# Hybrid block kernel: first x loaded alone, four weight blocks cast in the second phase, and the matmul stages of a phase put in another order

## Chip, cores and metric

The kernel runs on all 8 NeuronCores of one Trainium2 chip. Every core runs the same program on its own 4 of the 32 sequences. The metric is the device time in microseconds (us) of the slowest core.

## The reference, cut to what matters

One layer over x (32 x 2048 x 1024), with a per-layer embedding p (256 wide):

```python
h = rms_norm(x, g_pre)
u, v, z_a, q, f, inp, z_b, a_a, a_b = split(h @ w_in)            # nine products, 1024 columns each
y_a = (spatial_gating(gelu(u), gelu(v)) * silu(z_a)) @ w_branch_a  # layer norm of v, causal mix in chunks of 128
forget = lb + (1 - lb) * sigmoid(f)
o   = hgrn2(silu(q) * 128**-0.5, 1 - forget, log(forget), inp)     # gated linear attention, 8 heads of 128
y_b = (rms_norm(o, g) * silu(z_b)) @ w_branch_b
merged = sigmoid(a_a) * y_a + sigmoid(a_b) * y_b
x = x + rms_norm(merged @ w_out, g_post)
e = p @ w_ple
x = x + rms_norm(e * sigmoid(x @ w_ple_gate + b), g_ple)
```

## The kernel before, in words

A core works through 16 tiles of 512 tokens, one tile to a phase g (0 to 15). The second half of a tile's work is done a phase late: phase g runs the products of h for tile g ("cur"), and branch b, the output product and the gate product for tile z = g - 1 ("prv"). A 17th pass holds only the late half of the last tile. Each product with a 1024 x 1024 matrix is two weight blocks of 512 columns, and a tile of 128 x 512 outputs is eight matmuls into one PSUM bank. So a product is 8 such tiles, 4 to a block.

The engines have no planner: each runs a list written out by hand, in strict order, and meets the others at semaphores.

- **TensorE** (line 350 on), in a phase: Q, F, WB of z (branch b), INP, WO of z (output), U with the transposes of x1 between, V, WG of z (gate; each tile has a bias matmul and a PL tile with p), ZA, then AA with one `spatial` tile behind each AA tile and the transposes `tr_h` of the next x, WA, and last the scores with ZB and AB. Outside the scores the six banks are taken in rotation (`next_pb`), so a tile waits (`free`) until the bank used six tiles earlier is evacuated.
- **ScalarE** evacuates most tiles through an activation (`ev_F`, `ev_INP`), takes squares for the norms (`x_sq`, `wo_sq`, line 656), and the Ln and Exp of the forget gate (`f_ln`, `f_exp`).
- **VectorE** in a phase: for j = 0 to 7 the scan `f_scan`, `f_mid` and the products of key and query, with two `ev_WB` in each of the first four; `wo_ms`, `wo_x1`; the statistics and the norm of V; `wg_e` and `wg_n`, which evacuate PL and scale the gated term; the eight products with ZA (line 987); `x_ms` and two `x_scale` of the next x; then `ev_sp`, which evacuates the spatial tiles (line 994), with the other two `x_scale` between.
- **GpSimd (POOL)** in a phase: `merge`, the state, the reciprocal roots of all norms (`rsqrt`, line 1048), the add of the gated term into X1 (line 1159), `load_p`, and `x_rsqrt` of the next x. The gated term has two buffers: `wg_e` of part tb waits until the add of part tb - 2 is done.
- **SyncE (SP)** issues nearly all transfers: `load_weights` fills a ring of three weight slots in the order `stream`, each once the block three places earlier has been used; `load_x`, `load_res`, `store_y`.

The weights come in float32. In phase 0 the first 20 blocks of the stream are read with a cast to bf16 by GpSimd transfers (`cast_weights`) into the ring, and stored as bf16 in HBM (`store_cast`). The other six (WB, WO, WG) are staged: loaded as float32 into X1 (`load_stage`), converted on ScalarE (`convert`), and stored (`store_stage`). From phase 1 on every block is loaded as bf16.

## Time and profile before

| | |
|---|---|
| runs | 3633.46 us median of 3 (3632.31 to 3863.37) |
| the profiled execution | 3640.27 us, span of its slowest core (core 3) 3638.7 us |
| spans of the 8 cores | 3619.7 to 3638.7 us |
| TensorE busy | 3355.8 us, 92% |
| VectorE, ScalarE, GpSimd busy | 1778.4 us (49%), 1739.8 us (48%), 935.6 us (26%) |
| HBM | read 548.57 MB, written 60.82 MB by a core |

Busy shares are means over the whole span. The rows further down are of core 3; times in them are microseconds from the start of the span unless marked ns.

### The profile page before, as it was taken

What the parts mean: (1) busy time and instruction counts of PE and PEld (TensorE: products, weight loads), DVE (VectorE), ACT (ScalarE), POOL (GpSimd) and SP (SyncE); (2) the same over time, 40 slices, a digit from 0 to 9 for tenths busy, and PEclk for the clock granted to TensorE, in tenths of its full rate; (3) what the DMA queues carried; (4) which work ended last, traced back from release to release, by engine and by line L of the source; (5) the groups of instructions that cost most, each with busy time, mean ns of one, the idle gap of its engine ahead of it and who ended that gap; (6) DMA issues with size and microseconds to landing.
All of it is one profiled execution on the core that took longest, in us unless ns stands there. A gap on an engine that the chain in (4) does not pass through costs nothing.

```text
span 3638.7 us, 57916 instructions; the slowest of 8 cores (3619.7 to 3638.7 us)
## 1 busy us (share of the span) xinstructions
PE 3355.8 (92%) x18433; PEld 1594.3 (44%) x18433; DVE 1778.4 (49%) x2955; ACT 1739.8 (48%) x2905; POOL 935.6 (26%) x697
## 2 busy tenths in 40 slices
PE   4559999999999999999999999999999999999996
PEld 1224454444544444454444445444454544445442
DVE  2223655555365544536554464555536455553643
ACT  2424545445454544545455454544545454554532
POOL 0002322233222213322222232222222222232323
PEclk9879999999999999999999999999999999999998
DMA  8997444445344444434444443444544444454351
GB/s 202 240 219 201 150 153 161 167 152 182 126 170 154 160 168 155 166 135 163 165 162 167 161 157 137 162 159 157 188 151 152 142 162 166 157 182 147 121 177 69
DMA packets 97922, 588.00 MB, mean 162 GB/s; under 512 B 10582, under 2 KB 14806, under 8 KB 40284
## 3 DMA queue, kind: packets, MB, share of 16 engines
q1 hardware_dynamic: 90396, 559.13, 43.2%
q0 software_dynamic: 7232, 25.17, 4.9%
q8 instruction: 158, 2.59, 0.3%
q14 instruction: 136, 1.11, 0.1%
HBM read 548.57 MB, written 60.82 MB: 167 GB/s over the span
## 4 chain that ended last, share of the span: by engine, by line
PE 60%; DVE 15%; DMA 9%; issue 7%; POOL 5%; ACT 3%; DVEq 1%; SPq 0%; ACTq 0%; POOLq 0%
PE ps_PB L266 33%; PE ps_PB L276 16%; DMA s_wslot<-wsc 4%; POOL s_X L1159 3%; DVE s_cm L746 3%; PE ps_PB L408 3%; PE ps_TB L284 3%; DMA s_X<-wblk 2%; DVE s_bQ L959 2%; DVE s_bKF L777 2%; DVE s_gvt L880 2%; DVE s_wt L788 1%; ACT s_junk L656 1%; POOL s_stat L1048 1%; DMA s_S<-x 1%
## 5 line engine op out<-in xcount | busy, mean ns | idle before, releaser
L266 PE MATMUL ps_PB<-s_HB,s_wslot 128*128 128x512 bf16 x7168 | 1602.0, 380 | 86.3 <-ACT s_bZT L479 38.7
L266 PEld LDWEIGHTS ps_PB<-s_HB,s_wslot 128*128 128x128 bf16 x7168 | 690.1, 98 | 886.4 <-issue 107.2
L276 PE MATMUL ps_PB<-s_wslot,s_HB 128*128 128x512 bf16 x3072 | 711.2, 389 | 96.5 <-DVE s_wt L788 58.4
L276 PEld LDWEIGHTS ps_PB<-s_wslot,s_HB 128*128 128x128 bf16 x3072 | 299.8, 100 | 471.5 <-issue 155.0
L1048 POOL TENSOR_TENSOR s_stat<-s_stat,s_neghalf 128x1 f32<-128x1 f32 (+2 forms) x272 | 249.1, 916 | 717.5 <-DVE s_stat L839 321.8
L746 DVE TENSOR_TENSOR_SCAN s_cm<-s_rm,s_lf 128x512 f32<-128x512 f32 x128 | 155.5, 1215 | 522.8 <-ACT s_lf L519 522.7
L1072 POOL TENSOR_TENSOR s_bMA<-s_wt,s_bMA 128x512 bf16<-128x512 f32 x128 | 172.4, 1366 | 611.9 <-DVE s_wt L788 611.9
L1083 POOL TENSOR_TENSOR s_Sst<-s_Sst,s_el 128x1024 f32<-128x1024 f32 x60 | 119.3, 1989 | 688.1 <-DVE s_Sst L1022 572.2
L408 PE MATMUL ps_PB<-s_wslot,s_HB 128*128 128x512 bf16 x1024 | 243.6, 381 | 0.0
L266 PE MATMUL ps_PB<-s_bZT,s_wslot 128*128 128x512 bf16 x1024 | 231.3, 379 | 0.4 <-DVE s_bZT L886 0.4
L479 ACT ACTIVATE s_bZT<-ps_PB 128x512 bf16<-128x512 f32 x256 | 148.0, 602 | 164.1 <-PE ps_PB L266 162.5
L276 PE MATMUL ps_PB<-s_wslot,s_bMA 128*128 128x512 bf16 x1024 | 223.6, 379 | 2.5 <-POOL s_bMA L1072 2.5
L483 ACT COPY s_HB<-ps_TB 128x1024 bf16<-128x1024 bf16 x192 | 192.7, 1023 | 60.6 <-PE ps_TB L284 60.4
L1159 POOL TENSOR_TENSOR s_X<-s_gvt,s_X 128x1024 f32<-128x1024 f32 x64 | 151.0, 2360 | 222.4 <-DVE s_gvt L880 222.4
L828 DVE BATCH_NORM_STATS2 s_stat<-s_S 128x6 f32<-128x512 f32 x128 | 88.2, 692 | 244.4 <-ACT s_S L640 244.4
L527 ACT ACTIVATE s_feP<-s_cm 128x512 bf16<-128x512 f32 x128 | 80.6, 630 | 238.4 <-DVE s_cm L759 238.4
L1002 DVE SCALAR_TENSOR_TENSOR s_bMA<-s_bMA,ps_PB 128x512 bf16<-128x512 bf16 x128 | 88.0, 687 | 188.1 <-PE ps_PB L266 188.1
L1033 DVE TENSOR_TENSOR s_gvt<-ps_PB,s_bVS 128x512 f32<-128x512 f32 x128 | 82.5, 686 | 185.0 <-ACT s_wt L707 185.0
L479 ACT ACTIVATE s_bMA<-ps_PB 128x512 bf16<-128x512 f32 x128 | 76.2, 598 | 200.7 <-PE ps_PB L266 199.4
L692 ACT ACTIVATE s_bVS<-ps_PB 128x512 bf16<-128x512 f32 x128 | 76.4, 597 | 188.9 <-PE ps_PB L276 188.3
L1101 POOL TENSOR_TENSOR s_hb<-s_gvt,s_stat 128x1024 bf16<-128x1024 f32 x64 | 121.3, 1896 | 140.3 <-PE ps_TB L284 124.2
L276 PEld LDWEIGHTS ps_PB<-s_wslot,s_bMA 128*128 128x128 bf16 x1024 | 100.2, 98 | 123.5 <-issue 3.9
(113 smaller groups left out, 4012.2 us busy)
## 6 DMA issues: line engine op xcount, KB each, us to landing
s_wslot<-wsc SPq DMA_DIRECT2D x396, 1024.0 KB, 5.5
s_S<-x SPq DMA_DIRECT2D x16, 2048.0 KB, 8.1
s_X<-x SPq DMA_DIRECT2D x16, 2048.0 KB, 11.5
y<-s_X SPq DMA_DIRECT2D x64, 512.0 KB, 4.3
s_wslot<-wblk POOLq DMA_DIRECT2D x20, 1024.0 KB, 16.7
wsc<-s_wslot SPq DMA_DIRECT2D x20, 1024.0 KB, 17.5
s_X<-wblk SPq DMA_DIRECT2D x6, 2048.0 KB, 25.4
wsc<-s_HB SPq DMA_DIRECT2D x6, 1024.0 KB, 14.0
```

Source lines behind the costliest of these rows:

```text
L266: m = pe.matmul(PB[b][:, :], w[:, kc, cb * 128:(cb + 1) * 128], rhs[:, kc, :], start=kc == 0, stop=kc == 7)
L276: m = pe.matmul(PB[b][:, :], lhs[:, kc, tb * 128:(tb + 1) * 128], w[:, kc, :], start=kc == 0, stop=kc == 7)
L284: m = pe.transpose(TB[b - 6][:, k * 128:(k + 1) * 128], src, ident[:, :])
L408: pe.matmul(PB[b][:, :], HB[z % 2][:, kc, tb * 128:(tb + 1) * 128], w[:, kc, :], start=kc == 0, stop=False)
L479: act.activation(out=dst[:, j, :], in_=PB[b][:, :], func=func, scale=scale).then_inc(s_evac[b], 1)
L483: act.copy(out=dst[:, :, tb * 128:(tb + 1) * 128], in_=TB[b - 6][:, :].rearrange("p (a b) -> p a b", a=8)).then_inc(s_evac[b], 1)
L746: dve.tensor_tensor_scan(out=cmb[j % 2][:, :], data0=rm[:, :], data1=lf[j % 3][:, :], initial=0.0, op0=ALU.mult, op1=ALU.add).then_inc(s_s ...
L1048: return pool.tensor_tensor(out=out, in0=in_, in1=neghalf[:, 0:n], op=ALU.pow)
L1072: pool.tensor_tensor(out=bMA[:, jo, :], in0=wt[:, jo % 2, :], in1=bMA[:, jo, :], op=ALU.add).then_inc(s_mg, 1)
L1083: pool.tensor_tensor(out=Sst[:, :].rearrange("p (a b) -> p a b", a=8), in0=Sst[:, :].rearrange("p (a b) -> p a b", a=8), in1=el[:, :, k % ...
L1101: pool.tensor_tensor(out=hb[tb % 2][:, :].rearrange("p (a b) -> p a b", a=8), in0=gvt[tb % 2][:, :].rearrange("p (a b) -> p a b", a=8), in ...
L1159: pool.tensor_tensor(out=X1[:, tb, :], in0=gvt[tb % 2][:, :], in1=X1[:, tb, :], op=ALU.add).then_inc(s_y, 1)
```

## The change

Start: the first x is four transfers of 128 rows, ahead of every constant; the first three weight casts wait for the second of them; the constants follow later; w_ple and the gate's bias are cast by GpSimd transfers instead of copies on VectorE; the split of the spatial constant (`spatial_constant`) moves behind phase 0's forget gate. Weights: only WB is staged; WO and WG are cast in phase 1, two behind the merges on GpSimd and two behind the roots of V's norm, and stored by SP. Order on TensorE: Q, F, INP, WB, U, WO, V with the transposes of x1 between, ZA, WG, AA and the rest as before; the other engines follow, with `ev_WB` in the last four steps of j, `x_sq` of the next x among the gate's squares, and the products with ZA ahead of `wg_e`. On SP the second ZA and AA blocks are loaded earlier, and the first WG block ahead of `load_x`.

```diff
...
@@ -192,25 +193,32 @@
     stream = []
     for g in range(NT + 1):
         if g < NT:
-            stream += [(g, b) for b in gb(G_Q, G_F)]
+            stream += [(g, b) for b in gb(G_Q, G_F, G_INP)]
         if g > 0:
             stream += [(g - 1, b) for b in (BLK_WB, BLK_WB + 1)]
         if g < NT:
-            stream += [(g, b) for b in gb(G_INP)]
+            stream += [(g, b) for b in gb(G_U)]
         if g > 0:
             stream += [(g - 1, b) for b in (BLK_WO, BLK_WO + 1)]
         if g < NT:
-            stream += [(g, b) for b in gb(G_U, G_V)]
+            stream += [(g, b) for b in gb(G_V, G_ZA)]
         if g > 0:
             stream += [(g - 1, b) for b in (BLK_WG, BLK_WG + 1)]
         if g < NT:
-            stream += [(g, b) for b in gb(G_ZA, G_AA) + [BLK_WA, BLK_WA + 1] + gb(G_ZB, G_AB)]
+            stream += [(g, b) for b in gb(G_AA) + [BLK_WA, BLK_WA + 1] + gb(G_ZB, G_AB)]
     place = {gb_: i for i, gb_ in enumerate(stream)}
 
 
 
+
     NCAST = 20
-    STAGED = [BLK_WB, BLK_WB + 1, BLK_WO, BLK_WO + 1, BLK_WG, BLK_WG + 1]
+    LATE = [place[(0, b)] for b in (BLK_WO, BLK_WO + 1, BLK_WG, BLK_WG + 1)]
+    CASTS = list(range(NCAST)) + LATE
+    STAGED = [BLK_WB, BLK_WB + 1]
+
+    def nth(i, cast):
+
+        return sum(1 for k in range(i % NSLOT, i + 1, NSLOT) if (k in CASTS) == cast)
 
...
                     b, n = take("wsum", next_pb())
                     free(b, n)
                     pe.matmul(PB[b][0:1, :], onescol[:, 0:1], wsT[:, :, :].rearrange("p g t -> p (g t)"),
                               start=True, stop=True).then_inc(s_full[b], 1)
-                for jo in range(8):
-                    prod_F(2 * G_F, "F", g, jo, hT(g))
-            if prv:
-                for tb in range(NB):
-                    wait_evac(("ob", z, tb))
-                for jo in range(8):
-                    prod_F(BLK_WB, "WB", z, jo, HB[z % 2])
             if cur:
                 for half in range(2):
                     for tb in range(NB):
                         prod_T(2 * G_INP, "INP", g, tb, half, hT(g))
             if prv:
+                for tb in range(NB):
+                    wait_evac(("ob", z, tb))
+                for jo in range(8):
+                    prod_F(BLK_WB, "WB", z, jo, HB[z % 2])
+            if cur:
+                for jo in range(8):
+                    prod_F(2 * G_U, "U", g, jo, hT(g))
+            if prv:
                 pe.wait_ge(s_mg, 8 * z + 8)
                 for tb in range(NB):
                     for half in range(2):
                         prod_T(BLK_WO, "WO", z, tb, half, bMA)
-            for jo in range(8):
-                if cur:
-                    prod_F(2 * G_U, "U", g, jo, hT(g))
-                if prv and jo % 2 == 1:
-                    tr_x1(z, jo // 2)
             for half in range(2):
                 for tb in range(NB):
                     if cur:
                         prod_T(2 * G_V, "V", g, tb, half, hT(g))
+                    if prv and tb % 2 == 1:
+                        tr_x1(z, 2 * half + tb // 2)
+            if cur:
+                for jo in range(8):
+                    prod_F(2 * G_ZA, "ZA", g, jo, hT(g))
             if prv:
                 pe.wait_ge(d_p, 16 * g)
                 for tb in range(NB):
...
@@ -497,14 +508,15 @@
         def x_sq(g, tb):
             k = 4 * g + tb
             if tb == 0:
-                act.wait_ge(d_x, 16 * (g + 1))
+                if g > 0:
+                    act.wait_ge(d_x, 16 * g)
                 if g > 0:
                     act.wait_ge(s_xms, g)
-                if g > 1:
-                    act.wait_ge(s_egsq, 8 * (g - 1))
+            if g == 0:
+                act.wait_ge(d_x0[tb], 16)
...
                     f_exp(g, j)
-                    if 3 <= j < 7:
-                        ev_INP(g, 2 * (j - 3))
-                        ev_INP(g, 2 * (j - 3) + 1)
+                    if j < 4:
+                        ev_INP(g, 2 * j)
+                        ev_INP(g, 2 * j + 1)
                 act.wait_ge(s_elr, g + 1)
                 if g > 0:
                     act.wait_ge(s_st, 4 * g)
...
                 if g == 0:
-                    convert(2)
+                    convert(0)
+            if cur:
+                for j in range(8):
+                    ev_F("U", g, j, AF.Gelu, guT)
             if prv:
                 for tb in range(NB):
-                    if tb == 0:
-                        act.wait_ge(s_xsq, 4 * min(g + 1, NT))
                     wo_sq(z, tb)
                     if tb >= 1:
                         x1_cast(z, tb - 1) if tb < 3 else None
-            for j in range(8):
-                if prv and j == 0:
+            if cur:
+                act.wait_ge(s_KF, 8 * g + 8)
+            for i in range(8):
+                if prv and i == 0:
                     x1_cast(z, 2)
                 if cur:
-                    ev_F("U", g, j, AF.Gelu, guT)
-                if prv and j == 2:
+                    tb, half = i % NB, i // NB
+                    b = full(("V", g, tb, half))
+                    act.activation(out=xin[:, tb, half * 512:(half + 1) * 512], in_=PB[b][:, :],
+                                   func=AF.Gelu).then_inc(s_evac[b], 1)
+                if prv and i == 2:
                     x1_cast(z, 3)
-                if prv and j % 2 == 1:
-                    ev_tr("x1T", z, j // 2, HB[z % 2])
-            if g == 0:
-                convert(3)
-            if cur:
-                act.wait_ge(s_KF, 8 * g + 8)
-                for half in range(2):
-                    for tb in range(NB):
-                        b = full(("V", g, tb, half))
-                        act.activation(out=xin[:, tb, half * 512:(half + 1) * 512], in_=PB[b][:, :],
-                                       func=AF.Gelu).then_inc(s_evac[b], 1)
+                if prv and i % 2 == 1:
+                    ev_tr("x1T", z, i // 2, HB[z % 2])
+            if cur:
+                for j in range(8):
+                    if j == 0 and prv:
+                        evac_wait(("WB", z, 7))
+                    ev_F("ZA", g, j, AF.Silu, bZT)
             if prv:
                 for tb in range(NB):
                     for half in range(2):
@@ -655,22 +664,19 @@
                             act.wait_ge(s_egsq, k)
                         act.activation(out=junk[:, 0:512], in_=gvt[tb % 2][:, half * 512:(half + 1) * 512],
                                        func=AF.Square, accum_out=st_wg(tb, half)).then_inc(s_egsq, 1)
+                    if nxt:
+                        x_sq(g + 1, tb)
             if not cur:
                 break
+            if nxt and not prv:
+                for tb in range(NB):
+                    x_sq(g + 1, tb)
             if g == 0:
-                convert(4)
-            for j in range(8):
-                if j == 0 and prv:
-                    evac_wait(("WB", z, 7))
-                ev_F("ZA", g, j, AF.Silu, bZT)
-                if nxt and j % 2 == 1:
-                    x_sq(g + 1, j // 2)
-            if g == 0:
-                convert(5)
+                convert(1)
             for j in range(8):
                 ev_F("AA", g, j, AF.Tanh, bMA, 0.5)
                 if g == 0 and j == 4:
-                    act.wait_ge(d_cs, 16 * 6)
+                    act.wait_ge(d_cs, 16 * 2)
                 if nxt and j in (4, 6):
...
                           op=ALU.subtract).then_inc(s_cdve, 1)
+        x_ms(0)
+        dve.wait_ge(d_gp, 16)
+        for tb in range(NB):
+            x_scale(0, tb)
...
-        x_ms(0)
-        dve.wait_ge(d_gp, 16)
-        for tb in range(NB):
-            x_scale(0, tb)
-        for h in range(2):
-            dve.wait_ge(d_bg, 16 * (h + 1))
-            dve.tensor_copy(out=bg_row[0:1, h * 512:(h + 1) * 512], in_=lf[1][0:1, 0:512]).then_inc(s_cdve, 1)
-        for h in range(2):
-            dve.wait_ge(d_wp, 16 * (h + 1))
-            dve.tensor_copy(out=wp[:, h, :], in_=gvt[0][:, :]).then_inc(s_cdve, 1)
+        dve.memset(onescol[:, :], 1.0).then_inc(s_cdve, 1)
...
+                          in1=mbd[:, :].unsqueeze(1).broadcast_to([128, 4, 128]), op=ALU.mult).then_inc(s_cdve, 1)
+        dve.wait_ge(d_rm, 16)
+
+        def spatial_constant():
+
...
@@ -950,9 +954,9 @@
                         f_mid(g, j + 1)
                     else:
                         f_totals(g)
-                if prv and j < 4:
-                    ev_WB(z, 2 * j)
-                    ev_WB(z, 2 * j + 1)
+                if prv and j >= 4:
+                    ev_WB(z, 2 * j - 8)
+                    ev_WB(z, 2 * j - 7)
...
                     wo_x1(z, tb)
+            if g == 0:
+                spatial_constant()
...
                 v_norm(g, 3)
+            if cur:
+                for j in range(8):
+                    evac_wait(("ZA", g, j))
+                    if j == 0:
+                        evac_wait(("U", g, 7))
+                    dve.tensor_tensor(out=bZT[:, j, :], in0=bZT[:, j, :], in1=guT[:, j, :],
+                                      op=ALU.mult).then_inc(s_gz, 1)
...
                 wg_n(z, 3)
             if not cur:
                 break
-            for j in range(8):
-                evac_wait(("ZA", g, j))
-                if j == 0:
-                    evac_wait(("U", g, 7))
-                dve.tensor_tensor(out=bZT[:, j, :], in0=bZT[:, j, :], in1=guT[:, j, :],
-                                  op=ALU.mult).then_inc(s_gz, 1)
             if nxt:
...
+        pool.memset(ones_row[:, :], 1.0).then_inc(s_cpool, 1)
+        pool.wait_ge(d_x0[1], 16)
         for i in range(NSLOT):
             cast_weights(i)
-        pool.memset(ones_row[:, :], 1.0).then_inc(s_cpool, 1)
         pool.wait_ge(s_cdve, 1)
...
-                    merge(z, 2 * j)
-                    merge(z, 2 * j + 1)
+            if prv:
+                for j in range(8):
+                    merge(z, j)
+                if z == 0:
+                    cast_weights(LATE[0])
+                    cast_weights(LATE[1])
             if cur:
                 state(NB * g)
             if g == 0:
                 for i in range(9, 13):
                     cast_weights(i)
+
+                pool.dma_start(out=wp[:, :, :].rearrange("p a b -> p (a b)"), in_=wp_d).then_inc(d_bw, 16)
+                pool.dma_start(out=bg_row[:, :], in_=bg_d).then_inc(d_bw, 16)
             if prv:
                 for tb in range(NB):
                     k = 4 * z + tb
...
+            if z == 0:
+                cast_weights(LATE[2])
+                cast_weights(LATE[3])
             if prv:
                 for tb in range(NB):
                     k = 4 * z + tb
...
-        sp.dma_start(out=xin, in_=x_d[0:TT, :].rearrange("(b p) d -> p b d", p=128)).then_inc(d_x, 16)
+        for tb in range(NB):
+            sp.dma_start(out=xin[:, tb, :], in_=x_d[tb * 128:(tb + 1) * 128, :]).then_inc(d_x0[tb], 16)
+        sp.dma_start(out=lf[0][:, 0:16], in_=lbl_d).then_inc(d_lbl, 16)
         sp.dma_start(out=gpre_b[:, :], in_=gpre_d).then_inc(d_gp, 16)
         sp.dma_start(out=ident[:, :], in_=ident_d).then_inc(d_id, 16)
-        sp.dma_start(out=lf[0][:, 0:16], in_=lbl_d).then_inc(d_lbl, 16)
-        sp.dma_start(out=lf[2][:, :], in_=wsT_d).then_inc(d_ws, 16)
-        sp.dma_start(out=cmb[0][:, 0:128], in_=triu_d).then_inc(d_ws, 16)
-        sp.dma_start(out=lf[1][0:1, 0:512], in_=bg_d[:, 0:512]).then_inc(d_bg, 16)
-        sp.dma_start(out=gvt[0][:, :], in_=wp_d[:, 0:D]).then_inc(d_wp, 16)
-        for dst, src in ((mbd[:, :], mbd_d), (rm[:, :], rm_d), (gpost_b[:, :], gpost_d),
-                         (gple_b[:, :], gple_d), (hgF, hgF_d), (lngF, lngF_d)):
-            sp.dma_start(out=dst, in_=src).then_inc(d_c, 16)
-        load_stage(0)
-        store_cast(0)
-        sp.wait_ge(s_cdve, 5)
-        sp.dma_start(out=lf[1][0:1, 0:512], in_=bg_d[:, 512:1024]).then_inc(d_bg, 16)
-        sp.wait_ge(s_cdve, 7)
-        sp.dma_start(out=gvt[0][:, :], in_=wp_d[:, D:2 * D]).then_inc(d_wp, 16)
-        sp.wait_ge(s_cdve, 11)
+        sp.wait_ge(s_xms, 1)
+        sp.dma_start(out=wt[:, 0, :], in_=wsT_d).then_inc(d_ws, 16)
+        sp.dma_start(out=mbd[:, :], in_=mbd_d).then_inc(d_ws, 16)
+        sp.dma_start(out=rm[:, :], in_=rm_d).then_inc(d_rm, 16)
...
-        sp.dma_start(out=cmb[1][1:2, :], in_=bs_d).then_inc(d_r2, 16)
...
+        for i in range(NCAST):
             store_cast(i)
             if i == 3:
+                load_stage(0)
+                sp.dma_start(out=gpost_b[:, :], in_=gpost_d).then_inc(d_c, 16)
+            if i == 5:
+                sp.dma_start(out=gple_b[:, :], in_=gple_d).then_inc(d_c, 16)
+            if i == 9:
                 sp.wait_ge(s_spl, 10)
                 for r, (kl, kr) in enumerate(((0, 0), (0, 1), (1, 0), (1, 1), (0, 2), (2, 0))):
                     for q in range(2):
...
-            if i % 2 == 0 and i // 2 - 1 < 6:
-                k = i // 2 - 1
-                store_stage(k)
-                if k + 1 < 6:
-                    load_stage(k + 1)
+                store_stage(0)
+                load_stage(1)
             if i == 11 and NT > 1:
                 sp.wait_ge(s_vn, 4)
                 sp.dma_start(out=xin, in_=x_d[TT:2 * TT, :].rearrange("(b p) d -> p b d", p=128)).then_inc(d_x, 16)
+            if i == 12:
+                store_stage(1)
...
                 ring["n"] += 1
+                if i in LATE:
+
+                    continue
+                if i - 2 in LATE:
+                    store_cast(i - 2)
...
@@ -1284,13 +1304,14 @@
                 upto((z, BLK_WB + 1))
                 load_res(z)
                 if cur:
-                    upto((g, 2 * G_ZA))
+                    upto((g, 2 * G_ZA + 1))
+                    upto((z, BLK_WG))
                     if nxt:
                         load_x(g + 1)
                 else:
                     upto((z, BLK_WG + 1))
                 if cur:
-                    upto((g, 2 * G_AA))
+                    upto((g, 2 * G_AA + 1))
                 for tb in range(NB):
                     store_y(z, tb)
             if cur:
...
```

## Rows read from the trace of the kernel before

**Rows 1.** Time windows: us, each engine's busy us, granted clock, DMA share, GB/s.
```profile
150.00:182.00 32.00, 16.32 (x63) 6.45 (x62) 4.43 (x10) 7.63 (x9) 1.06 (x2) 0.82 0.97 253
500.00:1000.00 500.00, 484.75 (x2749) 234.54 (x2747) 244.37 (x410) 244.76 (x408) 136.10 (x95) 1.00 0.44 155
```

**Rows 2.** Waits of TensorE in the whole span: us in total, times, longest.
```profile
PE ps_PB L276 <- DVE s_wt L788: 58.4, 33, 2.4
PE ps_TB L284 <- DVE s_hn L738: 45.3, 4, 44.5
...
PE ps_PB L266 <- DMA s_wslot<-wsc: 16.0, 14, 2.3
PE ps_PB L266 <- DVE s_wt L815: 8.2, 21, 1.0
```

**Rows 3.** TensorE's timeline in a middle phase: start, length, then idle before and releaser.
```profile
1871.00 3.61 PE L276 MATMUL ps_PB<-s_wslot,s_HB 128*128 128x512 bf16 x16
...
1933.38 1.89 PE L408 MATMUL ps_PB<-s_wslot,s_HB 128*128 128x512 bf16 x8
...
1954.03 15.70 PE L266 MATMUL ps_PB<-s_HB,s_wslot 128*128 128x512 bf16 x72
...
1976.79 0.38 PE L305 MATMUL ps_PB<-s_RC,s_LC 12*128 12x512 bf16 x1
```

**Rows 4.** VectorE's timeline behind the gate product of the same phase.
```profile
1957.49 1.28 DVE L865 SCALAR_TENSOR_TENSOR s_gvt<-s_wt,ps_PB 128x512 f32<-128x512 f32 x2 [2.59 <-POOL s_X L1159]
...
1964.95 1.28 DVE L880 SCALAR_TENSOR_TENSOR s_gvt<-s_gvt,s_stat,s_gple_b 128x1024 f32<-128x1024 f32 x1 [3.13 <-POOL s_stat L1048]
1966.15 4.92 DVE L987 TENSOR_TENSOR s_bZT<-s_bZT,s_bGK 128x512 bf16<-128x512 bf16 x8
...
1974.98 2.06 DVE L886 SCALAR_TENSOR_TENSOR s_bZT<-ps_PB,s_small,s_bZT 128x512 bf16<-128x512 f32 x3
```

**Rows 5.** GpSimd's timeline, the same stretch.
```profile
1968.72 0.79 POOL L1061 DMA_DIRECT2D s_pT<-p  x1
1971.37 1.03 POOL L1048 TENSOR_TENSOR s_stat<-s_stat,s_neghalf 128x4 f32<-128x4 f32 x1 [1.86 <-DVE s_stat L729]
```

**Rows 6.** VectorE's timeline: second part of the gated term, same phase.
```profile
1944.46 0.69 DVE L865 SCALAR_TENSOR_TENSOR s_gvt<-s_wt,ps_PB 128x512 f32<-128x512 f32 x1 [0.63 <-ACT s_wt L648]
```

**Rows 7.** Scans of the forget gate, with and without branch b's evacuations in a step.
```profile
1860.45 1.23 DVE L746 TENSOR_TENSOR_SCAN s_cm<-s_rm,s_lf 128x512 f32<-128x512 f32 x1 [32.74 <-ACT s_lf L519]
...
1873.92 1.21 DVE L746 TENSOR_TENSOR_SCAN s_cm<-s_rm,s_lf 128x512 f32<-128x512 f32 x1
...
1879.61 1.21 DVE L746 TENSOR_TENSOR_SCAN s_cm<-s_rm,s_lf 128x512 f32<-128x512 f32 x1
...
1888.17 1.22 DVE L746 TENSOR_TENSOR_SCAN s_cm<-s_rm,s_lf 128x512 f32<-128x512 f32 x1
...
1891.05 1.22 DVE L746 TENSOR_TENSOR_SCAN s_cm<-s_rm,s_lf 128x512 f32<-128x512 f32 x1
```

**Rows 8.** TensorE and ScalarE in phase 0, around two long waits.
```profile
181.74 8.86 PE L266 MATMUL ps_PB<-s_HB,s_wslot 128*128 128x512 bf16 x32 [11.24 <-DMA s_wslot<-wblk]
...
238.00 1.06 ACT L507 ACTIVATE s_junk<-s_S 128x1024 bf16<-128x1024 f32 x1 [39.68 <-DMA s_S<-x]
...
325.83 7.07 PE L266 MATMUL ps_PB<-s_HB,s_wslot 128*128 128x512 bf16 x32 [0.94 <-DMA s_wslot<-wsc]
```

**Rows 9.** The page's transfers: by queue, then by issue with KB and us to landing.
```profile
q1 hardware_dynamic: 90396, 559.13, 43.2%
q0 software_dynamic: 7232, 25.17, 4.9%
...
s_wslot<-wsc SPq DMA_DIRECT2D x396, 1024.0 KB, 5.5
s_S<-x SPq DMA_DIRECT2D x16, 2048.0 KB, 8.1
s_X<-x SPq DMA_DIRECT2D x16, 2048.0 KB, 11.5
```

More of the change, by code:

```diff
@@ L162, in build @@
     d_c, d_id, d_gp = sem("d_const"), sem("d_ident"), sem("d_gpre")
[L163 removed]
+    d_lbl, d_bw, d_rm, d_ws, d_l2, d_g2 = [sem("d_" + n) for n in ("lbl", "bw", "rm", "ws", "l2", "g2")]
+    d_x0 = [sem("d_x0_%d" % i) for i in range(NB)]
     d_r2 = sem("d_r2")
@@ L372, in _ @@
                               start=True, stop=True).then_inc(s_full[b], 1)
-                for jo in range(8):
-                    prod_F(2 * G_F, "F", g, jo, hT(g))
+            if cur:
+                for half in range(2):
+                    for tb in range(NB):
+                        prod_T(2 * G_INP, "INP", g, tb, half, hT(g))
             if prv:
@@ L538, in wo_sq @@
                     act.wait_ge(s_wosq, k)
+                if k > 0 and tb + half == 0:
+                    act.wait_ge(s_egsq, 8 * z)
                 act.activation(out=junk[:, 0:512], in_=PB[b][:, :], func=AF.Square,
```

122 lines of the change are left out of this document (57 added, 65 removed).

## The prediction

> **What bounds the kernel now.** I read the time windows first. From 500 us to 1000 us TensorE is busy 484.75 of 500 us at full clock, with the transfers at 0.44; from 150 to 182 us it is busy 16.32 of 32 us while the transfers stand at 0.97 [rows 1]. So there are two regimes: phase 0 is held by its weight traffic, and the other fifteen by TensorE's own queue. The second view is the list of what TensorE waited for [rows 2]: 44.5 us for the first x, and 58.4 us in 33 short waits for VectorE's evacuation of branch b, about 3.9 us a phase. The third is the timeline of one middle phase on TensorE, VectorE and GpSimd [rows 3 to 7], to see what has slack where the order changes. The last is the timeline of phase 0, where ScalarE waits 39.68 us for the second x, and which ends when TensorE takes Q of phase 1 at 325.83 us [rows 8].
>
> **The order, f stage.** A step of the forget gate takes VectorE 5.69 us with two branch b tiles in it (1873.92 to 1879.61) and 2.88 us without (1888.17 to 1891.05) [rows 7]; a TensorE tile takes 15.70 / 9 = 1.74 us [rows 3]. Before, the slow steps come first and hold banks that INP wants. Afterwards INP comes first, evacuated by ScalarE beside the fast steps, two tiles in 2.88 us. F's end is 8 tiles ahead of INP's start at 1871.00, 1857.1 [rows 3], and the first scan starts 3.3 us later; the steps begin some 2 us behind it, so four fast ones end at about F + 17 and four slow ones at F + 40; the last two branch b tiles are evacuated at about F + 35, when U's fifth and sixth tile ask for their banks (F + 20 x 1.74 = 34.8). The 58.4 us [rows 2] go, but for some tenths a phase, and the merges are done by about F + 38, ahead of WO at F + 24 x 1.74 = 41.8. VectorE meets WO with an empty queue, so the 8.2 us of L815 go too. Loading AA's second block ahead of the stores takes away the 16.0 us of waits for bf16 blocks. Together 82.6 us in fifteen phases: **-5.5 a phase**.
>
> **The order, behind the gate product.** This is where a cover is lost. Let W be the start of the WG stage, 1933.38, which ends at 1954.03, W + 20.65. Before, ZA's eight tiles stand next, 8 x 1.74 = 13.9 us, then AA with its spatial tiles. The fourth spatial tile starts at 1976.79 [rows 3] and needs the bank of the first, which VectorE's first `ev_sp` frees. In the new order ZA lies ahead of W, so TensorE asks for that bank at 1976.79 - 13.9 - W = W + 29.5.
>
> When can VectorE free it? In its list wg_e, wg_n, `x_ms`, two `x_scale` stand ahead of `ev_sp`, as before. The gated term goes through two buffers, and each part waits for GpSimd's add of the part two back (the fourth starts at 1957.49, released by that add); the last `wg_n` starts at 1964.95 = W + 31.6 [rows 4]. Does this chain start earlier now? VectorE enters it some us earlier, but its second part, at 1944.46, waited for ScalarE and that for TensorE's own WG tile [rows 6]; from there on the chain is the same. The squares of the next x, 1.06 us each [rows 8], go in gaps of over 2 us on ScalarE. Then GpSimd adds the last part, issues the load of p from 1968.72 (0.79), and can take the roots of the next x at 1969.51; before, it waited until 1971.37, since VectorE did the ZA products of 4.92 us first [rows 4, 5]. From those roots to the first `ev_sp` VectorE took 1974.98 - 1971.37 = 3.61, and an `ev_sp` is 2.06 / 3 = 0.69. So the bank is free at 1969.51 + 3.61 + 0.69 = 1973.81 = W + 40.4. TensorE stands still for 40.4 - 29.5 = **10.9 us in each of the fourteen phases that have a next x**. In phase 15 the chain ends behind `wg_n`: W + 31.6 + 1.3 + 0.7 = 33.6, a stall of 4.1.
>
> The granted clock belongs to it. Behind an 11.24 us wait 32 matmuls took 8.86 us instead of 7.07 [rows 8], at a lower granted clock (0.82 in that window, between the levels of 1.2 and 2.4 GHz) [rows 1]: +1.8. Bounds: 0 (the 2 us waits of rows 2 left no trace in the clock of 1.00) and 2.8.
>
> The second WG block is now issued right behind the 2 MB load of x, and both leave when V is normalised, some 7 us behind V's end. A bf16 block lands in 5.5 us; a 2 MB load with a block just ahead of it took 11.5 instead of 8.1 [rows 9]. So the block lands some 11 us after its issue, 18 us behind V's end, and the WG stage wants it at 13.9 + 2.6 = 16.5. I take **+2 us**; bounds 0 (they share evenly and the small one is through first) and 3. By the Trainium skill (DMA: Bandwidth & Descriptors, "Queues, rings and completion order") descriptors of one issuing engine's ring are consumed in order on each DMA engine, which puts the block wholly behind x; without that order this term would be 0 and the sum 28 us lower. No row here shows the two side by side.
>
> A middle phase: -5.5 + 10.9 + 1.8 + 2.0 = **+9.2**, and 14 of them +129. Phase 15: -5.5 + 4.1 = -1.4. The last half pass keeps its order: 0.
>
> **Phase 0.** The ordinary queue moved 559 MB in 43.2% of 3638.7 us, 2.8 us a MB; GpSimd's moved 25.17 MB in 4.9%, 178 us, of which 16 loads of p (4 MB) are 12, so a cast block costs 166 / 20 = 8.3 us of all sixteen DMA engines and its store 2.9 [rows 9]. A staged block costs 3 MB, 8.8 us. Four fewer: -35 us of a phase that is at 0.97 of its transfers. Besides, the first x has landed before anything else is asked for (8.1 us for 2 MB), so the first wait shrinks from 44.5 to perhaps 18; but since the traffic sets the pace, of that only the part counts in which the transfers were not full. The second x, for which ScalarE stood 39.68 us with ZA half evacuated, TensorE with it [rows 8], is asked for with one staged block in flight instead of several. ScalarE still blocks there, behind it `convert(1)`, and AA with it. I take **-50**; bounds -35 (the traffic alone) and -65 (that wait of 39.7 gone and the start's 27 us nearly whole).
> The 24 small copies of the split and its chain of VectorE operations move behind the forget gate; cover: blocks come every 11.2 us, slower than 6.9 us of matmuls. If it were gone, the copies would come late for AA: within the bounds.
>
> **Phase 1.** GpSimd casts the WO blocks only after the eighth merge, at F + 38. Two casts are 16.6 us of transfer plus some 2 us to land: the first at F + 49, the second at F + 57. TensorE wants them at 41.8 and 43.5: about 14 us. SP stands at their stores, behind it the V blocks, which have time. The WG casts leave at V's end + 6 together with x: 16.6 + 5.9 + 2 give V + 30, wanted at 16.5: another 14. With the clock **+30**; bounds +12 (the casts run at the speed of ordinary reads) and +40. The Trainium skill (DMA: Bandwidth & Descriptors, "Measured") has 341 GB/s for a transfer of 1 MB from GpSimd; at that rate, an estimate, the 2.1 MB that a cast reads take 6.2 us instead of 8.3, this term would be +22 and the sum 8 lower.
>
> **Sum.** 3640.3 (the profiled execution, whose span is 3638.7) + 129 - 1.4 - 50 + 30 = 3748. The median of the runs is 6.8 us below the profiled execution, so **3741 us**, 3.0% slower.
>
> **Rivals.**
> 1. *The loss is real but small.* Everything at its kind end: no clock loss, no late WG block (-53 over 14 phases), phase 0 at -60, phase 1 at +15: 3741 - 53 - 10 - 15 = 3663, within 2%. For it: each of the four terms is an estimate. Against: the 10.9 comes from single rows. Chance 0.17.
> 2. *The stall isn't there: faster.* The gated term's chain and the next x are through before the fourth spatial tile, at W + 29.5. It decides at that point: the chain would have to be 10.9 us shorter. Then the clock loss goes too: 3741 - 14 x 12.7 - 4.1 = 3559, and without the late block 3531, 2 to 3% faster. For it: VectorE and GpSimd are busy 49% and 26% only. Against: the buffers' chain is one of latencies, its rows show a wait ahead of each part, and no edit touches it. Chance 0.10.
> 3. *The late casts cost more*: they hold GpSimd, SP and the three slots at once, and phase 0 saves only 35: 3741 + 15 + 15 + 14 x 1 = 3785. Chance 0.13.
> 4. *The order does as forecast*: chance 0.60, its own range 3700 to 3790.
>
> What a measurement can tell from no change is about 2% here, 3561 to 3706 us. The range of 8 in 10 takes in the forecast, the third rival and the most of the first: **3655 to 3795 us**. Slower by over 2%: nine tenths of the forecast and the third, 0.54 + 0.13 = 0.67; within 2%: the first, the last tenth and 0.02 of the second, 0.25; faster: the rest of the second, 0.08.
>
> **What would show it.** In the new profile: TensorE waiting 10 to 11 us on VectorE's `s_bZT` (line of `ev_sp`) ahead of the fourth spatial tile's first matmul, 14 times, the largest group of waits; the 33 waits for `s_wt` gone; a wait of about 2 us for a bf16 block in the gate stage; Q of phase 1 near 276 us; in phase 1 waits for `wblk` loads in WO and WG of about 14 us each; the distance from one load of x to the next 9 us longer. If the waits on `s_bZT` are under 5 us, the forecast is wrong in its main step.

## The result, and the profile after

The changed kernel is **slower: ratio 1.0247, interval 1.0203 to 1.0291**. In two of the four timed executions of each kernel one die or both ran at a lower granted clock, and the ratio and everything below compare the others: 3722.02 and 3723.08 us after, 3632.31 and 3633.46 before. The median of all four is 3943.18 us after (3722.02 to 4214.18) and 3697.38 before (3632.31 to 3863.37). The forecast was 3741 us, range 3655 to 3795: the two executions compared lie inside, 18 us below the forecast, and the median of four lies 148 us above the range.

The profiled execution took 3723.08 us, its span is 3721.5. TensorE's largest waits in it (engine, tile and line <- releaser: us in total, times, longest), where before they were those of [rows 2]:

```profile
PE ps_PB L313 <- DVE s_bZT L892: 150.4, 15, 10.5
PE ps_PB L274 <- ACT s_bMA L490: 42.0, 5, 41.2
PE ps_PB L274 <- DMA s_wslot<-wblk: 31.1, 5, 10.2
...
PE ps_PB L418 <- DMA s_wslot<-wsc: 16.5, 13, 3.0
PE ps_TB L292 <- DVE s_hn L744: 15.7, 4, 14.9
PE ps_PB L284 <- DMA s_wslot<-wblk: 15.5, 5, 5.9
```

The 33 waits for `s_wt` are no longer among them. In their place stands one wait at the spatial matmul (L313), for the eviction `ev_sp` (L892), and its longest is 10.5 us. The same stretch as in [rows 3], in the changed kernel: TensorE's timeline (start, length, then the idle time before, and its releaser).

```profile
1966.16 1.89 PE L418 MATMUL ps_PB<-s_wslot,s_HB 128*128 128x512 bf16 x8
...
1970.68 2.73 PE L418 MATMUL ps_PB<-s_wslot,s_HB 128*128 128x512 bf16 x8 [1.77 <-DMA s_wslot<-wsc]
...
1997.62 1.89 PE L274 MATMUL ps_PB<-s_HB,s_wslot 128*128 128x512 bf16 x8
2010.00 0.58 PE L313 MATMUL ps_PB<-s_RC,s_LC 12*128 12x512 bf16 x1 [10.49 <-DVE s_bZT L892]
...
2011.76 3.62 PE L274 MATMUL ps_PB<-s_HB,s_wslot 128*128 128x512 bf16 x8
2015.31 0.60 PE L313 MATMUL ps_PB<-s_RC,s_LC 12*128 12x512 bf16 x1
...
2016.11 1.89 PE L274 MATMUL ps_PB<-s_HB,s_wslot 128*128 128x512 bf16 x8
```

W, the start of the gate stage, is 1966.16. AA's fourth tile ends at 1999.5, and the fourth spatial tile starts at 2010.00 = W + 43.8. Behind it eight matmuls take 3.62 us instead of 1.89: the granted clock reads 0.50 from 2010 to 2014 us, the lower of the two levels, and 1.00 from 2016 on. VectorE in that stretch shows what held the bank:

```profile
2000.97 1.28 DVE L886 SCALAR_TENSOR_TENSOR s_gvt<-s_gvt,s_stat,s_gple_b 128x1024 f32<-128x1024 f32 x1 [3.11 <-POOL s_stat L1055]
2002.17 0.17 DVE L735 TENSOR_SCALAR s_stat<-s_stat 128x4 f32<-128x4 f32 x1
2006.71 2.48 DVE L744 SCALAR_TENSOR_TENSOR s_hn<-s_S,s_stat,s_gpre_b 128x1024 bf16<-128x1024 f32 x2 [4.37 <-POOL s_stat L1055]
2009.11 2.93 DVE L892 SCALAR_TENSOR_TENSOR s_bZT<-ps_PB,s_small,s_bZT 128x512 bf16<-128x512 f32 x4
```

It is idle for 3.11 and 4.37 us, with evictions ready to be done, since it works down its own list: last scaling of the gated term, mean of x's squares, two scalings of x, and only then `ev_sp`. What is late is the eviction's turn in the list; VectorE has time for it.

Where the 82.8 us of the span lie, phase by phase. A phase begins at the second half of Q, which TensorE takes behind the first pair of transposes of the output norm.

| | before, us | after, us | difference | forecast |
|---|---|---|---|---|
| phase 0 | 325.83 | 269.71 | -56.1 | -50 |
| phase 1 | 215.53 | 244.67 | +29.1 | +39.2 |
| phases 2 to 14 | 2790.25 | 2901.51 | +111.3, 8.56 each | +119.6, 9.2 each |
| from phase 15 on | 307.1 | 305.6 | -1.5 | -1.4 |

The two windows of phases 2 to 14 (us; busy us of TensorE, its weight loads, VectorE, ScalarE, GpSimd, each with its instructions; granted clock; DMA share; GB/s), first before, then after:

```profile
541.36:3331.61 2790.25, 2704.18 (x14979) 1289.77 (x14977) 1433.91 (x2379) 1390.64 (x2341) 753.72 (x547) 1.00 0.45 159
```

```profile
514.38:3415.89 2901.51, 2726.90 (x14979) 1300.72 (x14977) 1392.28 (x2379) 1382.35 (x2341) 751.25 (x547) 0.97 0.43 153
```

For the same number of matmuls TensorE is busy 22.7 us longer, at 0.97 of full clock instead of 1.00.

### The profile page after: what moved, and what is told of

Same layout as the page of the kernel before. It is cut to its first block, busy times and chain, and to the rows that moved or that the text cites. A ratio compares the mean times of both kernels' runs of the same rounds, so it can differ in the third digit from the quotient of the medians.

```text
span 3721.5 us, 57882 instructions; the slowest of 8 cores (3705.0 to 3721.5 us)
## 1 busy us (share of the span) xinstructions
PE 3379.4 (91%) x18433; PEld 1606.1 (43%) x18433; DVE 1727.6 (46%) x2951; ACT 1718.1 (46%) x2901; POOL 936.1 (25%) x703
## 4 chain that ended last, share of the span: by engine, by line
PE 60%; DVE 15%; DMA 9%; issue 7%; POOL 5%; ACT 3%; DVEq 1%; ACTq 0%; POOLq 0%; SPq 0%
PE ps_PB L274 32%; PE ps_PB L284 17%; DVE s_cm L752 4%; DMA s_wslot<-wsc 3%; POOL s_X L1176 3%; PE ps_TB L292 3%; DMA s_wslot<-wblk 3%; PE ps_PB L418 3%; DVE s_bKF L783 2%; DVE s_gvt L886 2%; DVE s_bQ L963 2%; DMA wsc<-s_wslot 2%; DMA s_S<-x 1%; DVE s_wt L794 1%; ACT s_junk L665 1%
## 5 line engine op out<-in xcount | busy, mean ns | idle before, releaser
L274 PE MATMUL ps_PB<-s_HB,s_wslot 128*128 128x512 bf16 x7168 | 1628.2, 385 | 80.8 <-ACT s_bMA L490 42.0
L274 PEld LDWEIGHTS ps_PB<-s_HB,s_wslot 128*128 128x128 bf16 x7168 | 698.3, 99 | 906.8 <-issue 137.8
L284 PE MATMUL ps_PB<-s_wslot,s_HB 128*128 128x512 bf16 x3072 | 686.5, 379 | 6.1 <-DMA s_wslot<-wblk 5.8
L284 PEld LDWEIGHTS ps_PB<-s_wslot,s_HB 128*128 128x128 bf16 x3072 | 295.5, 98 | 344.2 <-issue 8.4
L418 PE MATMUL ps_PB<-s_wslot,s_HB 128*128 128x512 bf16 x1024 | 251.5, 390 | 24.6 <-DMA s_wslot<-wsc 16.5
L313 PE MATMUL ps_PB<-s_RC,s_LC 12*128 12x512 bf16 x128 | 53.1, 415 | 150.6 <-DVE s_bZT L892 150.4
L871 DVE SCALAR_TENSOR_TENSOR s_gvt<-s_wt,ps_PB 128x512 f32<-128x512 f32 x128 | 85.2, 686 | 219.4 <-ACT s_wt L657 124.1
L418 PEld LDWEIGHTS ps_PB<-s_wslot,s_HB 128*128 128x128 bf16 x1024 | 101.1, 100 | 155.0 <-issue 42.5
L284 PEld LDWEIGHTS ps_PB<-s_wslot,s_bMA 128*128 128x128 bf16 x1024 | 100.8, 99 | 136.3 <-issue 17.8
## 6 DMA issues: line engine op xcount, KB each, us to landing
s_pT<-p POOLq DMA_DIRECT2D x16, 256.0 KB, 10.3
```

The lines of the kernel that those rows point to most:

```text
L274: m = pe.matmul(PB[b][:, :], w[:, kc, cb * 128:(cb + 1) * 128], rhs[:, kc, :], start=kc == 0, stop=kc == 7)
L284: m = pe.matmul(PB[b][:, :], lhs[:, kc, tb * 128:(tb + 1) * 128], w[:, kc, :], start=kc == 0, stop=kc == 7)
L418: pe.matmul(PB[b][:, :], HB[z % 2][:, kc, tb * 128:(tb + 1) * 128], w[:, kc, :], start=kc == 0, stop=False)
```

## Experiments

My theory: the loss is one wait per phase, made by moving ZA out of the place where it had covered VectorE's chain; the rest of the order is a gain, and the start a gain that the late casts eat in part. The rivals: the loss lies elsewhere in the new order; the loss only shows when all moves are together; VectorE is full and not merely in the wrong order.

### ZA put back, everything else as changed

```
# weight stream
-  stream += gb(G_V, G_ZA)      ... WG ...   gb(G_AA) + ...
+  stream += gb(G_V)            ... WG ...   gb(G_ZA, G_AA) + ...
# TensorE; ScalarE and VectorE accordingly
+  for jo in range(8): prod_F(2 * G_ZA, "ZA", g, jo, hT(g))   # behind WG
   for jo in range(8): prod_F(2 * G_AA, "AA", g, jo, hT(g))
```

> The changed kernel with one piece put back: the eight ZA tiles stand behind the gate product again, on every engine that takes part, and the x load is issued ahead of the second AA block as before; start, late casts and the rest of the order stay as changed. Theory (the loss is the wait of the fourth spatial tile, once per phase with a gate product): the wait on bank release falls from 10.5 us to about 0 in phases 1 to 14 and from 3.7 in phase 15, the lower clock behind it (1.75 us per phase) and the wait for the second WG block (1.3 per phase) go as well, so 3723 - 14 x (10.5 + 1.75 + 1.3) - 4 = about 3530 us (3520 to 3560). Rival A (the loss lies in the rest of the order, in ACT's or DVE's new queues): 3690 to 3725. Rival B (the wait moves to another tile as soon as this one is gone): 3600 to 3680, with another row of about 5 us in PE's waits.

Measured: 3513.97 to 3517.12 us, ratio to the kernel before **0.9678** (0.9661 to 0.9695). That is 207 us below the changed kernel. TensorE's waits for `s_bZT` of L887, the line of `ev_sp` here, come down to one line of 0.4 us, and none for a bf16 block in the gate stage is left. Phases 2 to 14:

```profile
506.74:3216.16 2709.42, 2693.02 (x14980) 1292.37 (x14977) 1410.04 (x2379) 1383.69 (x2341) 752.52 (x547) 1.00 0.47 163
```

2901.51 - 2709.42 = 192.1 us, 14.8 a phase, against an expected 13.5. By parts: the bank 136.3 (10.5 a phase), the WG block 16.5 (1.3), TensorE's busy time 2726.9 - 2693.0 = 33.9 (2.6, most of it the lower clock behind these two waits). Of the 5.4 us that are left, 3.8 are 14 waits of 0.3 us for `s_wt` that the core of this trace doesn't have. Rival A is out, and rival B too: no other wait took its place.

### ZA moved alone, everything else as before

```
-  stream += gb(G_U, G_V)           ... WG ...   gb(G_ZA, G_AA) + ...
+  stream += gb(G_U, G_V, G_ZA)     ... WG ...   gb(G_AA) + ...
# the ZA tiles ahead of the gate stage on TensorE, ScalarE and VectorE
# x squares with the gate's squares, in a scratch tile of their own
```

> The kernel before with that one piece alone: ZA ahead of the gate product, with the squares of x among the gate's squares and the x load behind the first WG block; start, casts, INP, U and WO as before. Theory: each of phases 1 to 14 gains the wait (10.5), the clock (1.75) and the second WG block's wait (1.3), phase 15 about 4: 3640 + 14 x 13.5 + 4 = about 3830 us; a little less (3805 to 3830) if part of the waits of before (L815, 0.5 per phase) is covered by the new one. Rival A (the piece costs nothing by itself, only with the other moves): 3640 to 3660. Rival B (only the wait, with the clock unchanged): 3790.

Measured: ratio **1.059** (1.0567 to 1.0612), 3842.81 us at the least, so +211 us where 190 were expected. The wait is the same to a tenth (10.49 us in most phases), and the f stage's waits stay beside it. The lines are of core 5:

```profile
PE ps_PB L306 <- DVE s_bZT L890: 150.9, 15, 10.9
PE ps_PB L277 <- DVE s_wt L792: 61.7, 33, 2.4
...
PE ps_PB L412 <- DMA s_wslot<-wsc: 28.2, 14, 3.7
```

So this piece costs by itself what it costs in the changed kernel, in either direction: +211 alone, -207 when it is put back. The rival of a cost that only the sum of the moves brings about is out; the miss of 21 us lies mainly in TensorE's busy time, which grows by 3.4 us a phase on core 5 where 1.75 were expected, and in the WG block (2 us each here and not 1.3).

### The other half of the order alone

```
-  stream += gb(G_Q, G_F) ... WB ... gb(G_INP) ... WO ... gb(G_U, G_V) ...
+  stream += gb(G_Q, G_F, G_INP) ... WB ... gb(G_U) ... WO ... gb(G_V) ...
# INP ahead of WB, U ahead of WO, x1 transposes among V's tiles
# upto(AA, first half)  ->  upto(AA, second half) ahead of the stores
```

> The kernel before with the other half of the new order alone: INP ahead of branch b, U ahead of the output product, the x1 transposes among V's tiles, ZA left behind the gate product; start and casts as before. Theory: the wait of the f stage (L788, 51 us in 28 waits of the middle phases) and that of L815 go, and the waits for the bf16 blocks: 15 x 5.0 = 75 us less, so about 3565 us (3555 to 3590). Rival (what the f stage gives back is lost again at U's or V's banks, or in waits for blocks): 3610 to 3640. Set against the run with the piece put back into the changed kernel, it prices start and late casts together: by the traces -56 + 20 = about -36 us.

Measured: ratio **0.974** (0.9719 to 0.9761), 3535.93 us at the least: 30 us better than expected. All three waits are gone but for 3.7 us. What came on top stands in the window of phases 2 to 14:

```profile
531.19:3235.09 2703.90, 2683.90 (x14979) 1288.09 (x14977) 1411.13 (x2379) 1384.76 (x2341) 751.12 (x547) 1.00 0.46 164
```

2790.25 - 2703.90 = 86.4 us, 6.6 a phase. The waits of before in that window were 51.4, 11.2 and 7.0 us and are now 3.5, which makes 66.1; TensorE's busy time fell from 2704.18 to 2683.90, 20.3. Together 86.4. Most of the busy time is the clock's. Before, some of the 2 us waits of branch b were followed by slow matmuls, as here in the timeline of the kernel before (the next 32 take 7.07 us in other phases):

```profile
1234.30 3.61 PE L276 MATMUL ps_PB<-s_wslot,s_HB 128*128 128x512 bf16 x16 [2.25 <-DVE s_wt L788]
1239.99 8.75 PE L276 MATMUL ps_PB<-s_wslot,s_HB 128*128 128x512 bf16 x32 [2.08 <-DVE s_wt L788]
...
1876.68 3.61 PE L276 MATMUL ps_PB<-s_wslot,s_HB 128*128 128x512 bf16 x16 [2.07 <-DVE s_wt L788]
1882.37 7.07 PE L276 MATMUL ps_PB<-s_wslot,s_HB 128*128 128x512 bf16 x32 [2.07 <-DVE s_wt L788]
```

8.75 - 7.07 = 1.7 us, in some phases and not in others. The mean clock of the long window still reads 1.00; two windows of 2 us behind the wait that ends at 1239.99 read 0.53 and 0.62 (kernel before; columns as in the windows above):

```profile
1240.00:1242.00 2.00, 2.00 (x6) 0.69 (x7) 2.00 (x3) 2.00 (x5) 2.00 (x2) 0.53 1.02 430
1242.00:1244.00 2.00, 2.00 (x7) 0.76 (x6) 2.00 (x2) 0.30 (x1) 0.70 (x1) 0.62 0.05 21
```

Eight of the thirteen phases have such a group, and together they are 13.3 of the 20.3 us. The other 7.0 are spread over all phases, those without a slow group too; what they are stays open.

This run also prices the start and the late casts, by difference to the run with ZA put back (same order, spans 3534.4 and 3515.6): phase 0 275.37 instead of 323.43, -48.1; phase 1 231.37 instead of 207.76, +23.6; phases 2 to 14 +5.5 (TensorE's busy time 9.1 more, its waits 3.5 less); the rest +0.1. So the late casts take back half of what phase 0 gains. How much of that gain is the new start, and how much the four staged blocks less, no run shows.

### The stages as changed, the banks released early

```
# VectorE
+  if nxt: x_ms(g + 1)
+  for j in range(3): ev_sp(g, j)
   wg_n(z, 3)
-  x_ms(g + 1)
   x_scale(g + 1, 0); x_scale(g + 1, 1)
-  for j in range(8):
+  for j in range(3, 8):
       ev_sp(g, j)             # x_scale(2), (3) behind j = 5, 6
# GpSimd: x_rsqrt(g + 1) ahead of the last x1 addition
# TensorE: tr_h behind jo = 5, 6, 7 instead of 3, 5, 7
```

> The changed kernel with the order of stages kept, and the release of the banks made early: DVE does the first three spatial evictions ahead of the last gate scaling and of the x scalings, x's mean of squares stands ahead of that scaling, POOL's rsqrt for x ahead of its last x1 addition, and PE's x transposes two AA tiles later. Theory (the wait is DVE's order and no want of banks or of DVE time): the 10.5 us wait and its clock loss go, 3723 - 14 x (10.5 + 1.75) = about 3550 us (3545 to 3580, the upper end if a transpose of x now waits 1 to 2 us for its scaled block). Rival A (DVE or ACT is simply full there, and the wait moves to the x transposes): 3650 to 3700 with 5 us or more at the transposes. Rival B (the wait is for something that the trace put down wrongly): 3715 to 3725.

Measured: ratio **0.9869** (0.9854 to 0.9885), 3581.91 us at the least: 140 us of the 207 come back with no stage moved. Rivals A and B are out: VectorE had the time, and only its order was wrong. Against the expected 3550 some 30 us are missing, of which 20.8 are longer waits for blocks in phases 2 to 14, and the list of waits shows what is late next:

```profile
PE ps_PB L418 <- DMA s_wslot<-wsc: 22.4, 13, 3.7
...
PE ps_PB L274 <- DMA s_wslot<-wsc: 21.2, 15, 5.2
...
PE ps_PB L313 <- DVE s_bZT L892: 6.0, 13, 0.5
```

The bank wait is down to 0.5 us. But TensorE now comes to branch a's product (WA, whose matmuls read `s_bZT`) 10 us earlier, and its weights have not come; nor have, as before, those of the second WG block: 16.5 us of waits for bf16 blocks in the changed kernel are 43.6 here. The stall had been the cover of WA's block. In phases 2 to 14 this order takes 213.2 us a phase against 208.4 with ZA in its old place. The longest wait at the WG block, and the eight matmuls behind it, which take 3.37 us instead of 1.89:

```profile
1896.68 1.89 PE L418 MATMUL ps_PB<-s_wslot,s_HB 128*128 128x512 bf16 x8
...
1903.13 3.37 PE L418 MATMUL ps_PB<-s_wslot,s_HB 128*128 128x512 bf16 x8 [3.71 <-DMA s_wslot<-wsc]
```

### The second WG block ahead of the x load

```
# SP, in phase g
   upto((g, 2 * G_ZA + 1))
-  upto((z, BLK_WG))
+  upto((z, BLK_WG + 1))
   load_x(g + 1)
```

In the changed kernel:

> The changed kernel with the second WG block issued ahead of the x load. Theory (that wait is the x load's place in the queue): 1.3 us of waiting and about 0.5 us of lower clock per phase go, and the 10.5 us wait stays, since it is set by DVE's and POOL's order: 3723 - 14 x 1.8 = about 3698 us (3695 to 3712). Rival A (every us won ahead of the spatial tiles is lost again at the fourth one, whose bank comes at a time that PE doesn't set): 3718 to 3725, with the wait at the bank 11.8 instead of 10.5. Rival B (the later x load delays the squares and so the release): slower than 3730.

Measured: ratio **1.0189** (1.0167 to 1.0211), 3705.36 us at the least, 17 us less than the changed kernel. Phases 2 to 14 take 2881.16 us, 20.4 less, 1.6 each. The waits for that block are gone, and those at the bank are what they were:

```profile
PE ps_PB L313 <- DVE s_bZT L892: 150.4, 15, 10.5
```

This contradicts rival A, and shows what TensorE's wait depends on. Counted from W, in the mean of phases 2 to 14, it starts at 29.9 us instead of 31.9 and ends at 40.4 instead of 42.4. The chain that frees the bank hangs on TensorE's own gate tiles, and so moves with them. The gain is small beside the intervals of the two ratios, which overlap; it is the waits and the length of the phases that show it.

In the kernel with the early release:

> The kernel of e4 (banks released early) with the second WG block issued ahead of the x load. In e4 PE waits per middle phase 1.7 us for that block and 1.1 for an AA block. Theory: with the bank wait gone these waits are on the path, so the first is won, with its clock: 3584 - 14 x 1.7 to 2.3 = 3552 to 3560 us, if the AA block is not later. Rival (the x load behind it now delays the AA block or x's transposes by as much): 3575 to 3590 us. In either case it stays above e1, 3515, which has the old place of ZA.

Measured: ratio **0.9793** (0.9776 to 0.9811), 3557.30 us at the least, 25 us less than without it. Phases 2 to 14 are 27.0 us shorter (2771.34 to 2744.35), 2.1 each. That is the gain that the theory expected. The waits for WA's block stay (my expectations had called it AA's). This order still stands 43 us above the one with ZA in its old place; of the 34.9 us that lie in phases 2 to 14, these waits are 13.4 and the rest of the bank wait is 5.6:

```profile
PE ps_PB L274 <- DMA s_wslot<-wsc: 20.3, 14, 2.9
```

### In phase 0, x ahead of the second staged block

```
   store_stage(0)
-  load_stage(1)
   ...
   sp.wait_ge(s_vn, 4)
   sp.dma_start(out=xin, in_=x_d[TT:2 * TT, :] ...)      # tile 1
+  load_stage(1)
```

> The kernel of e1 with one transfer of phase 0 moved: the second staged weight block (2 MB) is loaded behind the x load of tile 1 and not ahead of it. In e1 that x load lands 43 us after its issue and PE waits 43 us for ACT, which waits for it. Theory (the first 190 us of phase 0 are bound by the DMA engines, 0.96 to 1.01 of their time, so what stands ahead sets when x lands): x lands 5 to 10 us earlier, the staged block later, and phase 0 gets 3 to 10 us shorter: 3505 to 3512 us. Rival (the wait only changes its name, ACT's conversion of the staged block then being the late one ahead of AA): 3513 to 3518 us.

Measured: ratio **0.9642** (0.9622 to 0.9663), 3504.86 us at the least, against 3513.97 for the kernel it starts from: 9 us, and the best of all that ran. Phase 0 is 268.70 us instead of 275.37. The transfers of 135 to 195 us (tile <- source, KB each, median us from issue to landing), first with the staged block ahead, then with x ahead:

```profile
s_X<-wblk SPq DMA_DIRECT2D x1, 2048.0 KB, 21.4
s_S<-x SPq DMA_DIRECT2D x1, 2048.0 KB, 43.2
```

```profile
s_S<-x SPq DMA_DIRECT2D x1, 2048.0 KB, 32.9
s_X<-wblk SPq DMA_DIRECT2D x1, 2048.0 KB, 40.0
```

x lands 10.3 us sooner, and TensorE's wait for ScalarE falls from 43.1 to 31.8. The first wait of the kernel is 4.3 us longer here, for another reason (20.4 us for `ident` instead of 16.1 for `s_hn`), and 11.3 - 4.3 is about the 6.7 us by which the phase is shorter, so the staged block's delay costs nothing that shows. 9 us are little beside the intervals of the two ratios; the waits and the phase's length carry this. TensorE still stands for 32 us there, in a stretch in which the DMA engines are nearly full (0.94 of their time from 140 to 190 us, 0.99 in the kernel that this one starts from).

## Why the prediction was right and where it was wrong

**The stall behind the gate product: right in place, size and count.** It has the named releaser, the named line and the named tile, and phases 1 to 14 show 10.5 us each (forecast 10.9), phase 15 3.7 (forecast 4.1). In the phase shown both of its absolute times were late, and nearly equally: TensorE asks at W + 33.3 and not W + 29.5, the bank comes at W + 43.8 and not W + 40.4. That is the late WG block, which the forecast had added as a term of its own: with that block first, the run above has W + 29.9 and W + 40.4 in the mean. A forecast made as a difference of two chains with a common start forgives the shift. The runs confirm the cause twice, by the piece alone and by the piece put back.

**The clock: right in sum, by luck.** The forecast was +1.8 a phase, and TensorE's busy time grows by 1.75 a phase between the windows of before and after. But that is the sum of two terms that I had not seen apart. With the late bank and the late WG block it is 2.6 us a phase longer than in the run with ZA put back, most of it at the lower clock. The f stage, whose waits are gone, gives 1.6 back (20.3 / 13) by the run with that half alone, of which 1.0 is seen as slow groups of matmuls; between before and the run with ZA put back only 0.9 of it is seen (2704.18 - 2693.02 over 13 phases), and 2.6 - 0.9 is the 1.75. The step that failed here is the reason given for the lower bound, "the 2 us waits of rows 2 left no trace in the clock of 1.00": the mean over 500 us reads 1.00 with slow groups of 1.7 us in it, and TensorE's own rows show them. The 0.82 quoted beside it is of 150 to 182 us and ends where the 32 slow matmuls begin. The term **f stage** was mis-sized by that: -5.5 forecast, -6.6 measured.

**The second WG block: right in kind, too dear.** +2.0 forecast, a wait of 1.3 measured, and 1.6 for wait and clock together when it is removed. It was issued at about 1960 right behind x and landed by 1970.6. The order of the ring that I quoted from the Trainium skill (DMA: Bandwidth & Descriptors, "Queues, rings and completion order") agrees with both runs in which the block goes first: no wait for it is left.

**A middle phase:** 9.2 forecast, 8.56 measured.

**Phase 0: -50 forecast, -56.1 measured**, between its bounds. The first tile's wait fell to 14.9 us instead of 18. The second x was no better off: forecast as asked for with less in flight, it still took ScalarE 39.3 us of waiting (39.68 before [rows 8]) and TensorE 41.23. The gain lies in the start and in the four staged blocks less, not there.

```profile
14.91 1.01 PE L292 MATMUL ps_TB<-s_ident,s_hn 128*128 128x128 bf16 x8 [14.91 <-DVE s_hn L744]
...
198.04 3.57 PE L274 MATMUL ps_PB<-s_HB,s_wslot 128*128 128x512 bf16 x8 [41.23 <-ACT s_bMA L490]
```

**Phase 1: +30 forecast, +20.5 measured** (29.1 less a middle phase). This is the term that missed most. The waits came where they were named, at WO and at WG, but short:

```profile
346.00 3.57 PE L284 MATMUL ps_PB<-s_wslot,s_bMA 128*128 128x512 bf16 x8 [5.90 <-DMA s_wslot<-wblk]
353.36 6.81 PE L284 MATMUL ps_PB<-s_wslot,s_bMA 128*128 128x512 bf16 x23 [3.79 <-DMA s_wslot<-wblk]
...
397.80 1.89 PE L418 MATMUL ps_PB<-s_wslot,s_HB 128*128 128x512 bf16 x8 [1.09 <-DMA s_wslot<-wblk]
...
407.54 3.57 PE L418 MATMUL ps_PB<-s_wslot,s_HB 128*128 128x512 bf16 x8 [7.00 <-DMA s_wslot<-wblk]
```

9.7 us at WO and 8.1 at WG, where 14 and 14 were forecast. GpSimd's timeline shows when the casts were issued:

```profile
335.70 1.17 POOL L1119 DMA_DIRECT2D s_wslot<-wblk  x2
...
386.81 0.66 POOL L1119 DMA_DIRECT2D s_wslot<-wblk  x1
390.35 0.53 POOL L1119 DMA_DIRECT2D s_wslot<-wblk  x1 [2.87 <-PE ps_PB L274]
```

The two WO casts landed 10.3 and 17.7 us after 335.70, and the forecast's prices (2 us to land, 8.3 a cast) make 10.3 and 18.6: nearly right. By the rate that the Trainium skill gives (DMA: Bandwidth & Descriptors, "Measured"), an estimate, the second would have landed 2 + 2 x 6.2 = 14.4 us after the issue; the trace is far nearer to the other value. Of the 14 us, 1.7 went into the tile between the two waits, whose eight matmuls took 3.57 us instead of 1.89, and which the forecast had counted as clock on top; the rest is the second block's landing 0.9 us sooner, TensorE's coming 0.6 us later, and rounding.

At WG the first cast left 4 us behind V's end (382.8) and not 6, and the second landed 20.7 us after that, with x loaded beside them, where 24 were forecast: 5.3 us of wait in all, the larger part of the miss. So the step that failed is the time from V's end to the second WG block, V + 30 forecast and V + 24.7 measured. The +22 that the prediction names for cheap casts would have been nearer the 20.5, but by luck, since the casts were not that cheap.

**Sum: the step that failed.** The sum was +108 on the profiled execution, the trace has +82.8: -6.1 from phase 0, -10.1 from phase 1, -8.3 from phases 2 to 14. All are within the bounds given, and all lie on one side; the term mis-sized most is phase 1, with its late casts. The step that put the time outside the range is the last one of the sum: "The median of the runs is 6.8 us below the profiled execution, so 3741 us", with 3655 to 3795 around it, as if that median were a property of the kernel. It was one draw. The three executions of before already lay between 3632.31 and 3863.37, and a fourth (3761.3) moves their median from 3633.46 to 3697.38. The four of the changed kernel have 3943.18, 148 us above the range. A range for the median of a few runs on eight cores needed a term for that spread, and mine had none.

**The rivals.** The second (no stall, faster) is refuted by the waits. The first (small loss, 3663) had the clock and the WG block at nothing, and both are there. The third (late casts dearer) went the other way. The likeliest case was the right one, in sign and in its main mechanism.

## What to carry to other kernels

When a stage moves, ask first what it was covering: here eight tiles of independent matmuls hid a chain of latencies through three engines, and their move cost 207 us, more than all other parts of the change together gained. Compute for the first tile behind the gap when TensorE asks for its bank and when the in-order list of the evacuating engine comes to it; if that engine is idle in between, reorder its list, and then expect the weights to be late next. A short wait that repeats costs more than its length where matmuls behind it run at the lower clock; the mean clock of a long window hides this, and the rows of single groups of matmuls don't.
